# Dense down products that move weight columns, a norm by token blocks, and a reordered attention head in a two-layer decoder trunk

**Trace summary.** The page is one execution under the profiler, slowest core; times in us unless marked ns, Lnnn a source line. Parts: engine busy times, 40 slices in busy tenths (PEclk is TensorE's granted clock), DMA queues, the critical chain, the costliest instruction groups (busy, mean ns, idle before and its releaser), DMA issues.

```text
span 1303.6 us, 26606 instructions
## 1 busy us (share of the span) xinstructions
PE 1270.5 (97%) x11911; PEld 779.1 (60%) x11912; DVE 583.7 (45%) x894; ACT 264.6 (20%) x491; POOL 20.5 (2%) x57
## 2 busy tenths in 40 slices
PE   8999999999998999999999999999999999999997
PEld 5678899999944774334764334574565334375462
DVE  4877998888856540080320540170330170044143
ACT  3382444443445540000001001001001001000000
POOL 1000000000000000000000000000000000000000
PEclk9999999999999999999999999999999999999998
DMA  9996969799944189999999999999999999999994
GB/s 363 362 389 210 375 224 356 277 362 344 389 155 169 59 338 393 360 403 426 424 427 425 426 426 426 425 424 426 426 426 426 425 426 426 426 425 424 426 426 188
DMA packets 90919, 477.54 MB, mean 366 GB/s; under 512 B 6608, under 2 KB 33456, under 8 KB 68400
## 3 DMA queue, kind: packets, MB, share of 16 engines
q1 hardware_dynamic: 90496, 475.22, 90.5%
q10 hardware_dynamic: 304, 0.57, 0.1%
HBM read 474.72 MB, written 1.05 MB: 365 GB/s over the span
## 4 chain that ended last, share of the span: by engine, by line
PE 87%; DMA 7%; DVE 2%; SPq 1%; ACT 1%; issue 1%; ACTq 0%; DVEq 0%
PE psum L2243 37%; PE psum L2262 17%; DMA ring<-in_m_w_down 5%; PE psum L1947 5%; PE psum L1948 5%; PE psum L1949 5%; PE psum L1829 3%; PE psum L2037 2%; PE psum L1891 2%; PE psum L2094 2%; PE psum L2229 2%; DMA ring<-in_ada_w 2%; SPq L678 1%; PE psum L1730 1%; PE psum L2019 1%
## 5 line engine op out<-in xcount | busy, mean ns | idle before, releaser
L2243 PE MATMUL psum<-ring,xe 128*32 128x448 f32 x4320 | 413.5, 539 | 1.1 <-ACT sg L1081 1.1
L2243 PEld LDWEIGHTS psum<-ring,xe 128*32 128x32 f32 x4320 | 167.4, 110 | 234.9 <-issue 197.8
L2262 PE MATMUL psum<-ring,hT 128*32 128x256 f32 (+1 forms) x2524 | 211.1, 483 | 2.1 <-DMA ring<-in_m_w_down 2.1
L1562 DVE TENSOR_TENSOR sg<-sg,psum 128x1344 f32<-128x1344 f32 (+1 forms) x16 | 21.3, 1375 | 422.2 <-PE psum L2243 422.2
L2262 PEld LDWEIGHTS psum<-ring,hT 128*32 128x32 f32 x2524 | 116.9, 110 | 86.7 <-issue 43.1
L1577 DVE STREAM_TRANSPOSE hT<-sg 32x448 f32<-32x448 f32 x120 | 110.8, 934 | 26.6 <-PE psum L2262 25.3
L1947 PE MATMUL psum<-fh,dhi 128*128 128x256 f32 x352 | 100.9, 287 | 0.8 <-DVE dlo L1318 0.8
L1948 PE MATMUL psum<-fl,dhi 128*128 128x256 f32 x352 | 99.6, 283 | 0.0
L1949 PE MATMUL psum<-fh,dlo 128*128 128x256 f32 x352 | 99.6, 283 | 0.0
L1318 DVE TENSOR_TENSOR dlo<-ring,dhi 128x1024 fp32r<-128x1024 f32 x72 | 88.0, 1225 | 14.8 <-ACT dhi L916 13.0
L916 ACT ACTIVATE dhi<-ring 128x1024 fp32r<-128x1024 f32 x72 | 75.8, 1060 | 86.7 <-PE psum L1949 86.7
(11 more groups left out here) (331 smaller groups left out, 1300.0 us busy)
## 6 DMA issues: line engine op xcount, KB each, us to landing
ring<-in_m_w_gu SPq DMA_DIRECT2D x90, 1792.0 KB, 22.8
ring<-in_m_w_down SPq DMA_DIRECT2D x50, 1792.0 KB, 23.8
ring<-in_ada_w SPq DMA_DIRECT2D x24, 2048.0 KB, 13.9
ring<-in_f_w_gu SPq DMA_DIRECT2D x24, 1024.0 KB, 14.1
ring<-in_m_w_gu SPq DMA_DIRECT2D x26, 896.0 KB, 6.9
ring_more<-in_m_w_gu SPq DMA_DIRECT2D x11, 1792.0 KB, 23.1
ring_last<-in_m_w_gu SPq DMA_DIRECT2D x11, 1792.0 KB, 19.9
ring_last<-in_m_w_down SPq DMA_DIRECT2D x7, 1792.0 KB, 26.5
```

What stands on the lines that cost most here:

```text
L2243: ins = mm(banks[TB * g:TB * g + TB, seg, 0:SEG], block(n), w[:, c0:c0 + SEG], start=first, stop=last, skip_group_check=True)
L2262: ins = mm(sums[TB * g:TB * g + TB, o0 + 256 * part:o0 + 256 * part + size], hT[:, t, i, TB * b:TB * b + TB], raw(at // wide)[:, at % wide ...
```

**Timings so far.**

| what | value |
|---|---|
| median of 3 runs | 1305.86 us (1304.18 to 1307.43) |
| the profiled execution | 1305.36 us, span 1303.6 us |
| busy: PE, PEld, DVE, ACT | 1270.5, 779.1, 583.7, 264.6 us |
| HBM read | 474.72 MB, 365 GB/s over the span |

**Computes.**

```python
# end of layer 0: dense channel mixer
h = modulate(x, ffn_norm[0], sh2, sc2)
y = (silu(g) * u) @ w_down                  # g, u = split(h @ w_gu); w_down is 3072 x 1024
x = x + (1 + g2[:, None, :]) * y
# layer 1: one RMSNorm statistic of x, two differently modulated inputs
h = modulate(x, kv_norm, shift, scale)      # rms_norm(x, g) * (1 + scale) + shift
k, v = split(h @ w_kv); k = rotary(rms_norm(k, k_norm), cos, sin)
h = modulate(x, mix_norm[1], sh1, sc1)
q = rotary(rms_norm(h @ w_q, q_norm), cos, sin)     # 16 heads of 64, 4 key/value heads
o = softmax over the banded window with a sink column, times v   # by blocks of 128 tokens
x = x + (1 + g1[:, None, :]) * (o @ w_o)
# then: router, top 2 of 8 experts, each a SwiGLU with 1024 x 7168 and 3584 x 1024 weights
```

**Modification.** The down products swap their operands: a 128-token block of `gh` or `gl` is held still and 512 columns of the weights move, so the sums come out by tokens in four banks, one for each quarter (token block n, half h of the model width). The last four steps go quarter by quarter. Each quarter is copied to SBUF by ScalarE, transposed by TensorE, and added to the stream by VectorE; squares, mean, root and norm follow by token block. VectorE instead of ScalarE makes the query inputs, ScalarE's three rotary tables move into the dense stage, the query sums go through four banks, and the products, scores and transposes of the head come in another order.

```diff
+        down_bank = lambda n, h: bank[4 + 2 * n + h]
+        quarters = [(n, h) for n in range(NB) for h in range(2)]
+        qkv_bank = lambda T: bank[(0, 1, 4, 5, 0, 1)[T]]
...
 # ScalarE
-            norm(2)
+            def down_out(at):
+                n, h = quarters[at]
+                act.wait_ge(down_done, at + 1)
+                nc.scalar.activation(y_tok[:, n, 512 * h:512 * h + 512], down_bank(n, h)[:, :],
+                                     ACT.Copy).then_inc(down_moved, 1)
...
+            down_out(0)
+            down_out(1)
+            quarter_squares(0)
+            down_out(2)
+            quarter_squares(1)
+            block_rms(0)
+            quarter_squares(2)
+            down_out(3)
             act.wait_ge(mod_ready, 3)
-            for n in range(NB):
-                for k in range(KC):
-                    act.wait_ge(xn_done, 8 + 4 * n + k // 2 + 1)
-                    then(nc.scalar.activation(H[:, k, n * P:(n + 1) * P], A[:, k, n * P:(n + 1) * P], ACT.Identity,
-                                              scale=aff[:, 16 + k:17 + k], bias=mod[:, 48 + k:49 + k]), h_sig)
-            for k in range(KC):
-                then(nc.scalar.activation(C[:, k, :], A[:, k, :], ACT.Identity, scale=aff[:, 24 + k:25 + k],
-                                          bias=mod[:, 64 + k:65 + k]), h_sig)
+            kv_input(0, range(4))
+            quarter_squares(3)
+            kv_input(0, range(4, KC))
+            pair_copy(LATE_PAIR)
+            block_rms(1)
+            kv_input(1, range(KC))
...
 # VectorE
+            def residual_down(at):
+                n, h = quarters[at]
+                dve.wait_ge(down_turned, at + 1)
+                for j in range(4):
+                    k = 4 * h + j
+                    part = xT[:, k, n * P:(n + 1) * P]
+                    ins = v_.scalar_tensor_tensor(out=part, in0=down_turned_bank(at)[:, j * P:(j + 1) * P],
+                                                  scalar=gate1[:, 8 + k:9 + k], in1=part, op0=ALU.mult, op1=ALU.add)
+                xs.up(ins)
+            def block_normed(n):
+                block = slice(n * P, n * P + P)
+                dve.wait_ge(rms_done, 2 + n + 1)
+                then(v_.reciprocal(rstd[:, block], rms[:, block]))
+                for i in range(4):
+                    xn.up(v_.tensor_tensor(A[:, 2 * i:2 * i + 2, block], xT[:, 2 * i:2 * i + 2, block],
+                                           rstd[:, None, block].to_broadcast([P, 2, P]), ALU.mult))
+            def q_input(n):
+                block = slice(n * P, n * P + P)
+                dve.wait_ge(xn_done, 8 + 4 * (n + 1))
+                for k in range(KC):
+                    v_.tensor_scalar(C[:, k, block], A[:, k, block], aff[:, 24 + k:25 + k], mod[:, 64 + k:65 + k],
+                                     ALU.mult, ALU.add).then_inc(q_input_done, 1)
+            residual_down(0)
+            squares_paired(0)
+            residual_down(1)
+            squares_paired(1)
+            residual_down(2)
+            squares_paired(2)
+            block_normed(0)
+            residual_down(3)
+            squares_paired(3)
+            q_input(0)
             (rotary tables of key and query gains)
+            block_normed(1)
+            q_input(1)
...
 # TensorE
-                    i = part - 4
-                    for k in range(KC):
-                        last = stationary_split(bank[4 + k // 2][:, SEQ * (k % 2):SEQ * (k % 2) + SEQ], (n % WB, P * k),
-                                                (gh[:, t % 2, i, :], gl[:, t % 2, i, :]),
-                                                t == 0 and i == 0 and k % 2 == 0, False)
+                    for at in range(4):
+                        last = down_quarter(at, n)
+            def down_quarter(at, step):
+                t, part = dense_steps[step]
+                i, (n, h) = part - 4, quarters[at]
+                begins, ends = step == dense_steps.index((0, 4)), step == DSTEPS - 1
+                hi, lo = (w[:, step % WB, 512 * h:512 * h + 512] for w in (dhi, dlo))
+                of = lambda g: g[:, t % 2, i, n * P:(n + 1) * P]
+                mm(down_bank(n, h)[:, :], of(gh), hi, start=begins, stop=False, skip_group_check=True)
+                mm(down_bank(n, h)[:, :], of(gl), hi, start=False, stop=False, skip_group_check=True)
+                return mm(down_bank(n, h)[:, :], of(gh), lo, start=False, stop=ends, skip_group_check=True)
...
+            for at in range(3):
+                for n in before_last:
+                    down_quarter(at, n)
+            pe.wait_ge(gl_ready, PAIRS_DENSE)
+            for at in range(3):
+                for n in at_last:
+                    pe.wait_ge(dlo_ready, n + 1)
+                    last = down_quarter(at, n)
+                last.then_inc(down_done, 1)
+                if at:
+                    turn_quarter(at - 1)
+            for n in before_last:
+                down_quarter(3, n)
+            turn_quarter(2)
+            down_quarter(3, at_last[0])
+            block_stats(0)
+            down_quarter(3, at_last[1]).then_inc(down_done, 1)
             pair_sums(LATE_PAIR)
+            keep_clock(bank[6][:, :], 1)
+            turn_quarter(3)
+            keep_clock(bank[6][:, :], 2)
             for n in range(NB):
                 T, b = acc_bank()
                 for k in range(KC):
                     pe.wait_ge(h_done, KC * n + k + 1)
                     last = mm(b[:, :], H[:, k, n * P:(n + 1) * P], w_kv_[:, k, :], start=k == 0, stop=k == KC - 1)
+                    if n == 0 and k == 3:
+                        block_stats(1)
+                    if n == 0 and k == 5:
+                        pair_turn(LATE_PAIR)
...
-            q_products(4, range(6))
+            q_products(4, range(3))
             to_T(2)
+            q_products(4, range(3, 5))
             to_T(3)
+            q_products(4, range(5, 6))
+            scores(0)
             q_products(4, range(6, KC))
+            scores(1)
             acc_bank()
-            q_products(5, range(1))
-            scores(0)
-            q_products(5, range(1, 4))
-            scores(1)
-            q_products(5, range(4, KC))
+            q_products(5, range(4))
+            wait_free(pe, 2)
+            wait_free(pe, 3)
+            probs_T(0)
+            scores(2)
+            q_products(5, range(4, 7))
+            values(0)
+            q_products(5, range(7, KC))
             to_T(4)
+            probs_T(1)
+            scores(3)
+            pe.wait_ge(cpad_ready, 1)
             wait_free(pe, 4)
+            wait_free(pe, 5)
+            late_rows(27)
+            late_rows(26)
+            to_T(5)
+            values(1)
...
```

More of the change, by code:

```diff
@@ L213, in build @@
         PT = flat(G)[:, 0:12 * P].rearrange("p (b n) -> p b n", b=4)
+        y_tok = C[:, :, :].rearrange("p k n -> p (k n)").rearrange("p (b n) -> p b n", b=NB)
         htok = A[:, :, :].rearrange("p k n -> p (k n)").rearrange("p (b n) -> p b n", b=NB)
@@ L244, in build @@
         ring_full = [sem(f"ring_full{i}") for i in range(RING)]
-        unit_full = [sem(f"unit_full{i}") for i in range(JOB_SLOTS)]
+        unit_full = {i: sem(f"unit_full{i}") for i in range(JOB_SLOTS) if i <= SLOTS or i % 2 == 0}
         consts = sem("consts")
@@ L259, in build @@
         pair_copied = sem("pair_copied")
+        down_moved = sem("down_moved")
+        down_turned = sem("down_turned")
+        q_input_done = sem("q_input_done")
         pair_turned = sem("pair_turned")
@@ L491, in build @@
         sum_at_step, turn_at_step = pair_events()
-        assert max(sum_at_step.values()) + WB < DSTEPS - 2
+        assert max(sum_at_step.values()) + WB < DSTEPS - 2 and max(turn_at_step.values()) < DSTEPS - WB
         def halves_beside(t):
@@ L625, in build @@
         gu_bank = lambda t, i: bank[2 + i if t == 1 else i]
-        late_bank = lambda v: bank[0 if v == 26 else 7]
+        late_bank = lambda v: bank[v - 26]
         gate_banks, up_banks = psum[:, 0:3, :], psum[:, 3:6, :]
@@ L639, in build @@
         stat_bank = lambda q: bank[6 if q == 1 else 4]
+        down_bank = lambda n, h: bank[4 + 2 * n + h]
+        quarters = [(n, h) for n in range(NB) for h in range(2)]
+        down_turned_bank = lambda at: bank[(0, 1, 3, 4)[at]]
+        block_stat_bank = lambda n: bank[5 + n]
         scale_bank = lambda v: bank[2 + v % 2]
@@ L837, in norm @@
                 then(nc.scalar.activation(rms[:, :], stat_bank(q)[:, 0:SEQ], ACT.Sqrt, bias=eps[:, 0:1]), rmss)
-                if q == 2:
-                    pair_copy(LATE_PAIR)
             la, rd, tp = Signal(lam_a), Signal(row_done), Signal(tap_done)
@@ L923, in _, with rope_angles @@
                 nc.scalar.activation(fh[:, k, :], A[:, k, :], ACT.Copy).then_inc(fh_ready, 1)
+            ra = Signal(rope_a)
+            def rope_angles():
+                act.wait_ge(rope_d, 1)
```

(175 more changed lines are left out.)

**Effect.** Run time went down by 0.55%.

| what | before | after |
|---|---|---|
| median | 1305.28 us (1304.18 to 1307.43, 6 runs) | 1298.22 us (1296.17 to 1299.70, 6 runs) |
| ratio, 95% interval | | 0.9945 (0.9932 to 0.9958) |
| profiled execution, its span | 1305.36 us, 1303.6 us | 1299.70 us, 1298.0 us |
| busy: PE, PEld | 1270.5, 779.1 us | 1268.0, 764.9 us |
| HBM read | 474.72 MB | 474.72 MB |

What follows compares the result with a forecast made beforehand. TensorE was taken to set the pace where the change acts. Terms of about 5, 8 and 3 us summed to 16, taken as 15 for new waits: 1291 us predicted, range 1283 to 1301, faster 0.89.

Steps and rivals of the forecast that it cites:

- wider down products: Dense stage: twelve 512-column products at 0.22 us replace 24 of 256 at 0.12 us per down step; about 5 us saved.
- the norm by token blocks: Between last down product and queries: most of block 0's norm hides under down products; query start about 8 us nearer.
- the head: Head after the query products start: waits of 1.76 and 1.62 us are filled by query products, for about 3 us.
- new waits: Between the in-order queues: new waits take some gain back, so 15 us is taken instead of 16.
- a stall of 3 to 4 us ahead of block 1's products: Norm stretch: block 1's chain runs partly beside block 0's products, leaving a stall of some 3 to 4 us.
- VectorE's queue: Rival raised after the traces: VectorE's queue holds the norm back; block 1's norm first gives some 3 us; no chance given.
- Passing through the experts: Expert stream, near 426 GB/s: an earlier head frees ring slots, so it starts and ends earlier by about the same amount.

**Why the prediction had the direction and missed half of the gain.**

The prediction summed three terms, about 5 us from wider down products, 8 us from the norm by token blocks and 3 us from the head, took 1 us off for new waits, and expected all of it to reach the end. The measured gain is 7.1 us. Its main cause is two of the three terms: the wider products gave 3.3 us in the trace and the head 4.0 us. The norm by blocks gave 0.8 us instead of 8, and that is the step that failed. That the total still fell inside the range of 1283 to 1301 us is owed to the width of the range.

- **Wider down products: the mechanism right, the size not, 5 us forecast, 3.3 found.** A down step, one of 24, was 24 products of 256 columns at 0.12 us, 2.88 us; it became 12 of 512 columns. They took 0.2275 us each, not the 0.22 us estimated from bf16 products, so a step is 2.73 us, and 24 steps give 3.6 us by that and 3.3 us by the stage. The forecast's own figures, 2.88 and 2.64 us for a step, give 5.8 us and not 5. With each product cut back into two halves of 256 columns, and nothing else changed, the stage took 3.2 us longer and the kernel 3.0 us.

- **The norm by token blocks: wrong, 8 us forecast, 0.8 found.** The prediction took 351.68 us for the end of the down products, and so saw 8.8 us of emptiness before the first key/value product at 360.49 us. That is where the chain of waits (the work followed back from the last instruction, at each step to what released it) leaves TensorE. It left it there because VectorE could go on with four of eight column blocks. TensorE's own timeline shows down products until 354.39 us, and behind them the means, a conditioning sum and its transposes. From there to the first query product TensorE waited for 3.33 us in all (0.70, 0.56, 0.61 and 1.46), and reordering the same products could have given at most that and the 0.8 us of filler products, whose results nobody uses. After the change the waits are 1.20 us (0.89 and 0.31): 2.1 us were won. The means, which now move 128 columns for a block and no longer 256, took 1.8 us in place of 2.5. But the prediction also gave the new work no price of its own: the swap brings the sums out by tokens, and 16 transposes, 4 x 0.44 = 1.76 us, turn them back, on TensorE, ahead of the very products that are to start earlier. What ran under the last down products was hidden for ScalarE and VectorE only; for TensorE it was 2.27 us more ahead of the end of the down products (twelve of the transposes and block 0's mean). With every transpose made three times, 2.6 of the 3.5 us added came out at the query products, so there was only 0.9 us of room.

  The 8 us do not follow from the prediction's own parts either. It put the first key/value product 3 us and not 8.8 us behind the last down product (5.8 us), let the wait of 1.46 us before the queries go, and expected a stall of 3 to 4 us ahead of block 1's products: about 4 us in sum. The key/value products did start 2.9 us behind the last down product, but that had been 6.1 us and not 8.8; the wait before the queries went, and the stall was 0.31 us.

- **What the block order did do.** With the last four steps made whole, so that all quarters end together, the stretch from the last down product to the query products took 4.1 us longer (24.83 against 20.69 us, which counts the interleaved 2.27 us) and the kernel 4.4 us. The order by quarters thus pays for the copies, the transposes and the later residual that the swap causes. The norm change carried the cost of the wider products; it was no gain of its own beside them.

- **VectorE's queue was not it.** After the change the chain that ended last runs through VectorE and ScalarE for 12 us of this stretch, with 4 us of query inputs and rotary tables ahead of block 1's norm. With that norm put first, the stretch became 0.6 us shorter and the median 0.4 us lower. TensorE stood still for only 1.20 of those 12 us and worked on block 0's products for most of the rest. What it is worth by itself that VectorE and no longer ScalarE makes the query inputs, and that the three rotary tables moved into the dense stage, was not measured.

- **The head: right, 3 us forecast, 4.0 found.** Waits of 1.76 and 1.62 us were to be filled by query products. With three more of 0.36, 0.60 and 0.84 us the head had 5.18 us of waits; after the change two of 0.75 and 0.83 us are left. With the old head put back into the changed kernel the two long waits returned at the same lengths, the stage took 3.9 us longer and the kernel 3.1 us.

- **Passing through the experts: right, within what can be measured.** The first expert product came 7.07 us earlier in the trace, and the median fell by 7.1 us; that the two agree so closely is chance, as the profiled execution itself became only 5.6 us shorter. The expert stage by itself varied from 821.1 to 823.8 us from trace to trace, so a loss of about 1 us there could not be seen. The prediction let the weight stream carry the gain to the end. In the trace of the kernel after, TensorE's longest wait for a weight transfer behind the head is 1.9 us, while the queue that issues the transfers waits 380.6 and 208.4 us for expert products to free ring slots: TensorE sets the pace there for nearly all of the time.

**What to carry to other kernels.**

An engine's exposed idle time is to be read from its own timeline: where the chain of waits hops to another engine, the first one may go on working, and the gap in the chain is then larger than the gap on the engine. Work that is moved under the work of the bounding engine is hidden only if it runs on another engine; a swap of matmul operands that needs transposes pays for them on TensorE, so they belong into the sum with their own durations. A fixed cost per product is worth counting: here it was about 12 ns, and halving the products of 24 steps turned it into 3.3 us.

**What the runs showed of the hardware.**

The products of fp32r operands follow each other every 0.120 us with 256 columns and every 0.2275 us with 512, at a granted clock of 1.00, the level of 2.4 GHz. Read as a part that grows with the columns and a fixed part, the two widths give 0.1075 us for 256 columns and 12.5 ns for each product; other widths were not measured. The Trainium skill, TensorE: Matmul & The Clock Gate, section Back-to-back issue gap, gives N/2.4 + 2.5 ns as the warm gap of a matmul taken by itself, by which an estimate is 109 and 216 ns. For a kernel's stream of weight loads and products the same section gives about 131 ns at 512 columns. In the streams here every product has its own weight load, and the traces lie about 11 ns above the first figure in both widths and 96 ns above the second; the measurement decides. With each 512-column product cut into two halves the 0.120 us returned, so the fixed part comes with the product and its weight load; which of the two holds it was not separated.
